# A retention and gated-recurrence layer: last sums inside a step, 32 products moved to TensorE, side work around two unit borders

## The chip, the cores and the metric

The kernel runs on all 8 cores of one Trainium2 chip. Each core computes 128 of the 1024 rows of the output and shares nothing with the others. The metric is the device time of the slowest core, in microseconds.

## The reference, cut to what matters

```python
cond = silu(c)
mod = cond @ w_ada + b_ada                       # w_ada is 2048 x 6144
shift, scale, gate = split(mod, 3)
h = layernorm(x) * (1 + scale) + shift           # x is 1024 x 2048
rq, rk, rv, rg, hq, hf, hi, hg = split(h @ w_in) # w_in is 2048 x 7168
ret = rmsnorm(retention(rq, rk, rv)) * silu(rg)  # 4 heads
hgo = rmsnorm(hgrn2(hq, hf, hi)) * w * silu(hg)  # 8 heads
y = concat(ret, hgo) @ w_out
out = layernorm(alpha * x + gate * y) * ln_w + ln_b
```

## The kernel before

**Products.** Each float32 matrix is split into a high part (ScalarE's copy, `w_hi`, L1076) and a low part (VectorE's subtraction, `w_lo`, L1503), and a product takes three matmuls: high x high, high x low, low x high. Weights arrive through a ring of 8 slots of 256 KB, in the order of `RING_STEPS`. SyncE issues every load of weights, in that one order, and waits before each until the slot's last user is done (L622).

**Load phase.** x is normalised and transposed (TensorE L687). The first 4096 columns of w_ada, shift and scale, come in 32 chunks of 1 MB (`ada(i)`, L570), four to a round, through four buffers; round j = 0 to 7 serves two of the 16 row blocks of h. VectorE's `ada_add(i)` multiplies the four [128 x 512] tiles of a chunk by one value of cond per partition and adds them into two accumulators (L1468 the first into each, L1472 the others). TensorE's `mod_sums(j)` then sums over partitions with 8 matmuls against a column of ones (16 records in the trace) into bank `aux`, VectorE's `mod_columns(j)` makes shift and scale of it (L1514, L1515), ScalarE forms two row blocks of h and their high parts (L1084, L1086), VectorE's `low_h(j)` their low parts (L1521), and with it `split_lo` makes the low parts of the weights of ring steps 2j and 2j + 1.

Unit 0 (hf 0) of the matmuls runs beside this: step kp uses row blocks 2kp and 2kp + 1, in an "all" half (`all_step`, 24 matmuls of 512 columns into bank group `main`) and an "early" half (`early_step`, 42 of 256 columns into the other banks). `mod_sums(kp + 2)` follows step kp, for kp 0 to 5. `ada_used` counts VectorE's products; a buffer is loaded again once its four are counted.

**Units.** After that come hq 0, hv 0, hf 1, hi 1, hf 2, hi 2, hf 3, hi 3, rk 0, rk 1, rg 2, rg 3 and the last unit g, each of 8 steps. At every step each engine has its own list of side work, written out by hand: `SIDE_JOBS` for TensorE (behind the step's matmuls, in banks sc0, sc1, aux), and the functions `chains` for ScalarE and VectorE. At step 0 the chain stands before the splits of that step, at the others behind them. The first columns of the next unit wait until a bank of `main` has been read (`bank_read`): for an hf unit by ScalarE's exponentials (`forget_exps`, L1227 and L1228), for an hi unit partly by VectorE (L1570).

The gate's 2048 columns of w_ada come in 64 "gate" ring steps, 16 to a block, one VectorE product each (`gate_add`, L1549, L1552); `gate_sum` sums a block on TensorE. Units hf 1 to rk 0 hold one gate step per step, hi 1 two.

Of the kernel before, what the change touches and what calls it, by code (L numbers as in the profile page):

```python
# [25 lines left out]
P = 128  # L26
# [13 lines left out]
W = 256  # L40
STEPS = 8
# [49 lines left out]
GATE_UNIT, GATE_BLOCKS = UNIT_NO["hf", 1], D // 512  # L91
GATE_STEPS = NK * GATE_BLOCKS

RING_STEPS, GATE_AT = [], {}
for _u, (_kind, _i, _all, _own) in enumerate(UNIT):
    if _u == LAST_OWN:
        continue
    if _kind == "g":
        for _k in range(NK):  # L100
            RING_STEPS += [("wa", _u, _k), ("wb", _u, _k)]
        continue
    for _kp in range(STEPS):
        if _all is not None:
            RING_STEPS.append(("all", _u, _kp))
        if _u == 0:
            RING_STEPS.append(("early", 0, _kp))
        if _own is not None:
            RING_STEPS.append(("own", _u, _kp))
        if _u in ALSO:  # L110
            RING_STEPS.append(("also", _u, _kp))
        if GATE_UNIT <= _u <= UNIT_NO["rk", 0]:
            _first = sum(len(gates) for gates in GATE_AT.values())
            GATE_AT[_u, _kp] = [_first + g for g in range(2 if _u == UNIT_NO["hi", 1] else 1)]
            RING_STEPS += [("gate", 0, g) for g in GATE_AT[_u, _kp]]
# [15 lines left out]
AT_STEP = [(u, n) for u, (kind, _, _, _) in enumerate(UNIT) for n in range(NK if kind == "g" else STEPS)]  # L131
START_SPLITS = 2 * STEPS + 6

# [85 lines left out]
for _u, _step, _jobs in (  # L220
        (0, 1, ("qturn",)), (0, 3, ("kturn0", "kturn1")), (0, 4, ("kturn2", "kturn3")),
        (0, 5, ("scores0",)), (0, 6, ("scores1", "hg_state")), (0, 7, ("hg_o",)), (1, 3, ("mix",))):
    for _job in _jobs:
        _side(UNIT_NO["hf", 1] + _u, _step, _job, 0)
# [47 lines left out]
def hymba_layer(nc, x, c, positions, core_tab, w_ada, b_ada, w_in, lb_logits, hg_norm_w, w_out, ln_w, ln_b, out):  # L272
# [178 lines left out]
    lb_ready, ln_ready = sem("lb_ready"), sem("ln_ready")  # L451
    ada_used = sem("ada_used")
    mod_done, mod_ready = sem("mod_done"), sem("mod_ready")
# [108 lines left out]
    def _(sp):  # L562
        def ada(i):

            if i >= ABUFS:
                sp.wait_ge(ada_used, 4 * (i - ABUFS + 1))
            k, j = 4 * (i % 4), i // 4
# [106 lines left out]
    def _(pe):  # L674
# [5 lines left out]
        def turn_x(t):  # L680
            pe.wait_ge(x_normed, t + 1)
            for b in range(4):
# [5 lines left out]
                last.then_inc(x_turned, 1)  # L688

        def mod_sums(j):  # L690

            pe.wait_ge(ada_used, 16 * (j + 1))
            if j:
                pe.wait_ge(mod_ready, j)
            else:
                pe.wait_ge(smalls_placed, 1)
            for c in range(4):
                for part in range(2):
                    last = mm(aux[:, W + 4 * j + c:W + 4 * j + c + 1], ada_sum[j % 2][part][:, c * P:(c + 1) * P],
                              ones[:, 0:1], start=(j == 0 and c == 0 and part == 0), stop=(part == 1))  # L700
            last.then_inc(mod_done, 1)

        for t in range(NT):
            turn_x(t)
            if t == SMALLS_AFTER:
                pe.wait_ge(smalls_in, 64)
                nc.tensor.transpose(sc0[:, 0:P], smalls[:], ident[:]).then_inc(smalls_turned, 1)
        mod_sums(0)
        mod_sums(1)

# [48 lines left out]
        def early_step(kp):  # L759
# [4 lines left out]
            for b, bank in enumerate((own, sc0, sc1, aux)):  # L764
                if b == 0 and kp == 0:
                    pe.wait_ge(smalls_placed, 1)
                elif b == 3:
                    pe.wait_ge(mod_ready, min(kp + 2, NK // 2))
                for ti in range(2 if b < 3 else 1):
# [199 lines left out]
        for u, (kind, i, all_col, own_col) in enumerate(UNIT):  # L969
# [25 lines left out]
            for kp in range(STEPS):  # L995
                if all_col is not None:
                    all_step(u, kp)
                if u == 0:
                    early_step(kp)
                if own_col is not None:  # L1000
                    own_step("own", u, kp)
                if u in ALSO:
                    own_step("also", u, kp)
                if u == 0 and kp < STEPS - 2:
                    mod_sums(kp + 2)
# [20 lines left out]
    def _(act):  # L1026
# [279 lines left out]
        def chains(u, n):  # L1306
# [16 lines left out]
            elif (kind, i) == ("hf", 1):  # L1323
# [8 lines left out]
                elif n == 6:  # L1332
                    copy_state("hg_state", 0)
                elif n == 7:
                    copy_o("hg_o", 0, 0)
            elif kind == "hi":
                hf_chain(i, n)
                if i == 1 and n == 0:
                    read_own(("hg", 0), g_raw[:])
                elif i == 1 and n == 1:  # L1340
                    gate_sigmoid(g_raw[:], ("hg", 0), 0)
                    head_rstd(0, 2)
                elif i == 1 and n == 3:
                    copy_mixed(0)
# [82 lines left out]
    def _(dve):  # L1427
# [31 lines left out]
        def ada_add(i):  # L1459
            dve.wait_ge(ada_loaded[i % ABUFS], 32 * (i // ABUFS + 1))  # L1460
            if i % 4 == 0 and i >= 8:
                dve.wait_ge(mod_done, i // 4 - 1)
            for kk in range(4):
                w, c_k = ada_in[i % ABUFS][:, kk, :], cond[:, 4 * (i % 4) + kk:4 * (i % 4) + kk + 1]
                no = 4 * i + kk
                acc = ada_sum[(i // 4) % 2][no % 2][:]
                if i % 4 == 0 and kk < 2:
                    ts(acc, w, c_k, None, ALU.mult).then_inc(ada_used, 1)  # L1468
# [54 lines left out]
        for j in range(1, NK // 2):  # L1523
            for i in range(4 * j, 4 * j + 4):
                ada_add(i)
                sooner = j == NK // 2 - 1
                if i == 4 * j + (0 if sooner else 1):
# [260 lines left out]
        def chains(u, n):  # L1788
# [5 lines left out]
            elif (kind, i) == ("hf", 1):  # L1794
# [10 lines left out]
                elif n == 6:  # L1805
                    select_scores(0, 1)
                elif n == 7:
                    head_squares(2, 0)
            elif kind == "hi":
                hf_chain(i, n)  # L1810
                if i == 1 and n == 2:
                    gate_heads(2, g_raw[:], 0)
# [312 lines left out]
```

## Time and profile before

| what | us |
|---|---|
| median of 3 runs (lowest, highest) | 928.42 (928.12, 932.54) |
| the profiled execution | 927.79 |
| span of its slowest core, core 1 | 926.0 |
| TensorE matmuls busy in the span | 837.1 (90%) |
| VectorE busy | 565.6 (61%) |
| ScalarE busy | 381.3 (41%) |
| GpSimd busy | 161.4 (17%) |

A share of busy time is a mean over stages with different limits; the rows below are read by stage. TensorE's matmul ends are modelled and matmuls overlap, so starts are more reliable than ends. The line L676 is a helper through which nearly all matmuls go; the tiles tell them apart.

### The profile page before, as it was taken

The numbers are of one execution on the slowest core, as the hardware profiler recorded it, in microseconds if no ns is written. First come the engines' busy times: TensorE is split into PE (matmuls) and PEld (weight loads), VectorE is DVE, ScalarE is ACT, GpSimd is POOL, SyncE is SP. The second block draws the span as 40 slices with busy tenths as digits, with TensorE's granted clock in tenths as the row PEclk, the third lists the DMA queues.
The fourth block names the chain that finished last, engine by engine and source line by source line (L and its number), as shares of the span: only waits on it lengthen the run. The fifth ranks groups of instructions, "written<-read, shape, count | busy, mean of one in ns | idle before, by whom it ended". The sixth has DMA issues, their size and how long they took to land. (4 is left out here: it accounts for less than half of the span.)

```text
span 926.0 us, 13480 instructions; the slowest of 8 cores (915.9 to 926.0 us)
## 1 busy us (share of the span) xinstructions
PE 837.1 (90%) x5297; PEld 761.1 (82%) x5297; DVE 565.6 (61%) x932; ACT 381.3 (41%) x626; POOL 161.4 (17%) x186
## 2 busy tenths in 40 slices
PE   2618998898999999999999999999998999999994
PEld 2517888797888998899988999999998888777862
DVE  5978888624743674434743256444739667774787
ACT  2623243429314631246322363225334546442761
POOL 0000000000410150000600005071510632300341
PEclk9867777788899999999999999999999999999996
DMA  9989999326443453334333434344358265532991
GB/s 285 293 238 276 288 283 297 94 79 194 136 129 100 138 138 102 113 107 135 103 103 111 129 111 127 93 138 148 103 142 267 70 181 166 156 122 69 284 331 66
DMA packets 129135, 149.27 MB, mean 161 GB/s; under 512 B 7960, under 2 KB 106608, under 8 KB 127664
## 3 DMA queue, kind: packets, MB, share of 16 engines
q1 hardware_dynamic: 127840, 144.90, 52.2%
q0 software_dynamic: 512, 3.41, 1.0%
q8 instruction: 42, 0.69, 0.3%
q10 hardware_dynamic: 720, 0.10, 0.1%
q14 instruction: 21, 0.17, 0.1%
HBM read 147.33 MB, written 1.05 MB: 160 GB/s over the span
## 5 line engine op out<-in xcount | busy, mean ns | idle before, releaser
L1503 DVE TENSOR_TENSOR w_low<-w_raw,w_high 128x512 fp32r<-128x512 f32 x240 | 178.8, 776 | 184.8 <-ACT w_high L1076 184.3
L1076 ACT ACTIVATE w_high<-w_raw 128x512 fp32r<-128x512 f32 x246 | 150.5, 629 | 254.7 <-DMA w_raw<-w_in 251.3
L676 PE MATMUL main<-w_high,h_hi 128*128 128x256 f32 x640 | 182.8, 286 | 1.9 <-ACT g_k L1228 1.5
L676 PE MATMUL main<-w_high,h_lo 128*128 128x256 f32 x640 | 181.1, 283 | 0.0
L676 PE MATMUL main<-w_low,h_hi 128*128 128x256 f32 x640 | 181.1, 283 | 0.0
L676 PEld LDWEIGHTS main<-w_high,h_hi 128*128 128x128 f32 x640 | 122.7, 192 | 2.2 <-issue 2.2
L676 PEld LDWEIGHTS main<-w_low,h_hi 128*128 128x128 f32 x640 | 122.8, 192 | 0.0
L676 PEld LDWEIGHTS main<-w_high,h_lo 128*128 128x128 f32 x640 | 122.7, 192 | 0.0
L676 PE MATMUL main<-h_hi,w_high 128*128 128x512 f32 x256 | 109.8, 429 | 3.7 <-DVE v_buf L1570 2.5
L676 PE MATMUL main<-h_lo,w_high 128*128 128x512 f32 x256 | 107.3, 419 | 0.0
L676 PE MATMUL main<-h_hi,w_low 128*128 128x512 f32 x256 | 106.9, 417 | 0.0
L2036 POOL COPY k_own<-g_k 128x128 f32<-128x128 f32 x8 | 4.4, 548 | 489.6 <-DVE g_s L1711 489.6
L1472 DVE SCALAR_TENSOR_TENSOR ada_sum<-ada_in,vecs,ada_sum 128x512 f32<-128x512 f32 x112 | 76.7, 746 | 20.1 <-DMA ada_in<-w_ada 19.9
L676 PE MATMUL own<-w_high,h_hi 128*128 128x256 f32 x240 | 69.8, 291 | 2.8 <-DVE w_low L1503 2.7
L676 PE MATMUL own<-w_low,h_hi 128*128 128x256 f32 x240 | 69.5, 290 | 0.0
L676 PE MATMUL own<-w_high,h_lo 128*128 128x256 f32 x240 | 69.5, 290 | 0.0
L676 PEld LDWEIGHTS main<-h_hi,w_high 128*128 128x128 f32 x256 | 53.3, 208 | 14.5 <-issue 2.6
L676 PEld LDWEIGHTS main<-h_hi,w_low 128*128 128x128 f32 x256 | 52.8, 206 | 11.8
L676 PEld LDWEIGHTS main<-h_lo,w_high 128*128 128x128 f32 x256 | 53.1, 207 | 10.1
L676 PEld LDWEIGHTS own<-w_high,h_hi 128*128 128x128 f32 x240 | 48.0, 200 | 5.0 <-DVE w_low L1503 3.7
L1084 ACT ACTIVATE lnx_t<-lnx_t,vecs 128x1024 f32<-128x1024 f32 x16 | 19.8, 1236 | 76.7 <-DVE vecs L1515 76.7
L676 PEld LDWEIGHTS own<-w_low,h_hi 128*128 128x128 f32 x240 | 48.1, 200 | 1.3
(327 smaller groups left out, 1633.0 us busy)
## 6 DMA issues: line engine op xcount, KB each, us to landing
w_raw<-w_in SPq DMA_DIRECT2D x224, 256.0 KB, 3.6
ada_in<-w_ada SPq DMA_DIRECT2D x64, 512.0 KB, 9.6
w_raw<-w_ada SPq DMA_DIRECT2D x64, 256.0 KB, 3.4
x_in<-x SPq DMA_DIRECT2D x8, 1024.0 KB, 17.2
ew_raw<-w_out SPq DMA_DIRECT2D x30, 256.0 KB, 9.9
x_raw<-x SPq DMA_DIRECT2D x16, 448.0 KB, 3.9
w_raw<-w_out SPq DMA_DIRECT2D x22, 256.0 KB, 8.7
xw_raw<-w_out SPq DMA_DIRECT2D x6, 256.0 KB, 8.3
```

Of the source, the lines that this page charges most:

```text
L676: return nc.tensor.matmul(*a, skip_group_check=True, **k)
L1076: fn(high_of(step), raw_of(step), ACT.Copy).then_inc(w_hi_ready, 1)
L1084: fn(lnx_t[:, k, :], lnx_t[:, k, :], ACT.Identity, bias=shift_t[:, k:k + 1], scale=scale1_t[:, k:k + 1])
L1472: stt(out=acc, in0=w, scalar=c_k, in1=acc, op0=ALU.mult, op1=ALU.add).then_inc(ada_used, 1)
L1503: tt(low_of(step), raw_of(step), high_of(step).bitcast(F32), ALU.subtract).then_inc(w_lo_ready["dve"], 1)
L2036: nc.gpsimd.tensor_copy(k_own[:, cc * P:(cc + 1) * P], g_k[:, cc, OWN])
```

## The change

Five edits.

1. `mod_sums(7)` stands between the all half and the early half of step 6 and no longer behind step 5.
2. VectorE's `mod_columns(5)` follows `ada_add(24)` instead of `ada_add(25)`, and `low_h(5)` with its two splits follows `ada_add(26)` instead of `ada_add(27)`: the order that round 7 had already.
3. Of chunks 0 to 7 VectorE multiplies three of the four tiles. The fourth goes through TensorE: four matmuls against a column of cond, into the same columns of `aux`, before that round's sums. SyncE's load waits for both engines.
4. The first copy of o out of bank sc0 (ScalarE) and its head squares (VectorE) move from the last step of hf 1 to step 0 of hi 1, on ScalarE behind the exponentials and the reads of `own`. TensorE's transposes "mix" and ScalarE's copy of them move from step 3 to step 4 of hi 1.
5. Steps 6 and 7 of hi 1 hold one gate step instead of two, and steps 2 and 3 of hf 2 two instead of one.

```diff
+GATE_TWICE = [(UNIT_NO["hi", 1], _kp) for _kp in range(6)] + [(UNIT_NO["hf", 2], _kp) for _kp in (2, 3)]
-            GATE_AT[_u, _kp] = [_first + g for g in range(2 if _u == UNIT_NO["hi", 1] else 1)]
+            GATE_AT[_u, _kp] = [_first + g for g in range(2 if (_u, _kp) in GATE_TWICE else 1)]
+PE_CHUNKS = 8
+def on_dve(i):
+    return 3 if i < PE_CHUNKS else 4
+def dve_products(i):
+    return 4 * (i + 1) - min(i + 1, PE_CHUNKS)
-        (0, 5, ("scores0",)), (0, 6, ("scores1", "hg_state")), (0, 7, ("hg_o",)), (1, 3, ("mix",))):
+        (0, 5, ("scores0",)), (0, 6, ("scores1", "hg_state")), (0, 7, ("hg_o",)), (1, 4, ("mix",))):
 # SyncE, ada(i)
-                sp.wait_ge(ada_used, 4 * (i - ABUFS + 1))
+                sp.wait_ge(ada_used, dve_products(i - ABUFS))
+                if i - ABUFS < PE_CHUNKS:
+                    sp.wait_ge(ada_pe_used, i - ABUFS + 1)
 # TensorE
+        def mod_product(i):
+            j, part = i // 4, i % 4
+            if i == 0:
+                pe.wait_ge(smalls_placed, 1)
+                pe.wait_ge(cond_ready, 1)
+            elif part == 0:
+                pe.wait_ge(mod_ready, j)
+            pe.wait_ge(ada_loaded[i % ABUFS], 32 * (i // ABUFS + 1))
+            k = 4 * part + 3
+            for c in range(4):
+                last = mm(aux[:, W + 4 * j + c:W + 4 * j + c + 1], ada_in[i % ABUFS][:, 3, c * P:(c + 1) * P],
+                          cond[:, k:k + 1], start=(i == 0 and c == 0), stop=False)
+            last.then_inc(ada_pe_used, 1)
-            pe.wait_ge(ada_used, 16 * (j + 1))
+            pe.wait_ge(ada_used, dve_products(4 * j + 3))
-        mod_sums(0)
-        mod_sums(1)
+        for j in range(2):
+            for part in range(4):
+                mod_product(4 * j + part)
+            mod_sums(j)
-                if u == 0:
+                if u == 0 and kp == STEPS - 2:
+                    mod_sums(NK // 2 - 1)
+                    early_step(kp)
+                elif u == 0:
                     early_step(kp)
-                if u == 0 and kp < STEPS - 2:
+                if u == 0 and kp < STEPS - 3:
                     mod_sums(kp + 2)
 # ScalarE, chains (VectorE moves head_squares(2, 0) in the same way)
-                elif n == 7:
-                    copy_o("hg_o", 0, 0)
                 if i == 1 and n == 0:
                     read_own(("hg", 0), g_raw[:])
+                    copy_o("hg_o", 0, 0)
-                elif i == 1 and n == 3:
+                elif i == 1 and n == 4:
                     copy_mixed(0)
 # VectorE
-            for kk in range(4):
+            for kk in range(on_dve(i)):
-                sooner = j == NK // 2 - 1
+                sooner = j >= NK // 2 - 2
```

## Rows read from the trace of the kernel before

**Rows 1.** Cores: span from first to last instruction, mean granted TensorE clock.
```profile
core 1: 926.0 us, clock 0.927
core 2: 924.5 us, clock 0.932
```

**Rows 2.** Core 1, busy time of each engine in stages.
```profile
core 1: us, PE busy (x) PEld busy (x) DVE busy (x) ACT busy (x) POOL busy (x), PEclk, DMA share, GB/s
44.00:56.00 12.00, 2.48 (x19) 2.25 (x18) 9.80 (x21) 4.37 (x10) 0.00 (x0) 0.78 0.58 162
76.00:170.00 94.00, 89.33 (x470) 80.17 (x471) 79.45 (x127) 34.03 (x36) 0.00 (x0) 0.76 0.96 283
350.00:850.00 500.00, 493.14 (x3345) 455.50 (x3344) 274.15 (x445) 199.91 (x330) 108.46 (x120) 0.99 0.42 127
```

**Rows 3.** Core 1, TensorE in order of time, load phase: start, duration, what.
```profile
40.94 5.54 PE L687 MATMUL main<-ident,x_in 128*128 128x128 f32 x32 [1.19 <-DVE x_in L1485]
...
72.64 3.57 PE L676 MATMUL aux<-ones,ada_sum 128*128 128x1 f32 x16 [12.41 <-DVE ada_sum L1472]
...
155.01 2.30 PE L676 MATMUL aux<-ones,ada_sum 128*128 128x1 f32 x16 [1.75 <-DVE ada_sum L1472]
157.88 0.79 PE L676 MATMUL main<-h_hi,w_high 128*128 128x512 f32 x1 [0.57 <-DVE w_low L1503]
174.15 3.41 PE L676 MATMUL aux<-ones,ada_sum 128*128 128x1 f32 x16 [2.97 <-DVE ada_sum L1472]
```

**Rows 4.** Core 1, VectorE in order of time, load phase.
```profile
48.57 8.03 DVE L1472 SCALAR_TENSOR_TENSOR ada_sum<-ada_in,vecs,ada_sum 128x512 f32<-128x512 f32 x12
...
59.27 2.74 DVE L1472 SCALAR_TENSOR_TENSOR ada_sum<-ada_in,vecs,ada_sum 128x512 f32<-128x512 f32 x4 [0.55 <-DMA ada_in<-w_ada]
...
147.56 2.74 DVE L1472 SCALAR_TENSOR_TENSOR ada_sum<-ada_in,vecs,ada_sum 128x512 f32<-128x512 f32 x4
152.22 2.74 DVE L1472 SCALAR_TENSOR_TENSOR ada_sum<-ada_in,vecs,ada_sum 128x512 f32<-128x512 f32 x4 [1.91 <-DMA ada_in<-w_ada]
154.87 2.35 DVE L1521 TENSOR_TENSOR h_lo<-lnx_t,h_hi 128x1024 fp32r<-128x1024 f32 x2
...
158.35 0.87 DVE L1468 TENSOR_SCALAR ada_sum<-ada_in,vecs 128x512 f32<-128x512 f32 x2
...
170.16 1.28 DVE L1503 TENSOR_TENSOR w_low<-w_raw,w_high 128x512 fp32r<-128x512 f32 x2
```

**Rows 5.** Core 1, loads that SyncE issues (chunk 4, first half of chunk 8).
```profile
45.54 0.92 SPq L570 DMA_DIRECT2D ada_in<-w_ada  x2
...
61.51 0.92 SPq L570 DMA_DIRECT2D ada_in<-w_ada  x1
```

**Rows 6.** Core 2, VectorE in order of time: chunk 27.
```profile
153.64 2.74 DVE L1472 SCALAR_TENSOR_TENSOR ada_sum<-ada_in,vecs,ada_sum 128x512 f32<-128x512 f32 x4 [0.17 <-DMA ada_in<-w_ada]
```

**Rows 7.** Core 1, one step of hf 1 early and late, and step 6 of unit 0.
```profile
219.57:227.47 7.90, 7.90 (x38) 6.85 (x37) 3.50 (x6) 7.83 (x14) 0.00 (x0) 0.81 0.23 72
259.08:266.16 7.08, 7.08 (x39) 5.98 (x37) 3.86 (x6) 1.90 (x3) 0.00 (x0) 1.00 0.47 138
177.60:181.30 3.70, 3.70 (x9) 2.93 (x10) 2.46 (x5) 3.37 (x3) 0.00 (x0) 0.50 0.00 0
```

**Rows 8.** Core 1, TensorE in order of time, unit hi 1 and the start of hf 2.
```profile
289.68 0.36 PE L676 MATMUL main<-w_high,h_hi 128*128 128x256 f32 x1 [1.54 <-ACT g_k L1228]
...
315.68 0.38 PE L883 MATMUL sc<-ident,o_buf 128*128 128x128 f32 x2
317.44 1.02 PE L676 MATMUL aux<-ones,gate_acc 128*128 128x1 f32 x8 [1.38 <-DVE gate_acc L1552]
...
348.90 0.77 PE L676 MATMUL main<-h_hi,w_high 128*128 128x512 f32 x1 [2.46 <-DVE v_buf L1570]
```

**Rows 9.** Core 1, ScalarE: the first copy of o.
```profile
288.17 0.38 ACT L1190 ACTIVATE o_buf<-sc 128x256 f32<-128x256 f32 x1 [6.39 <-PE sc L676]
```

**Rows 10.** Core 1, VectorE: two gate products ahead of the read into v_buf.
```profile
346.55 1.60 DVE L1552 SCALAR_TENSOR_TENSOR gate_acc<-w_raw,vecs,gate_acc 128x512 f32<-128x512 f32 x2
```

**Rows 11.** Core 1, the chain that ended last: its one long DMA piece.
```profile
886.97 17.21 DMA w_raw<-w_out
```

More of the change, by code:

```diff
@@ L451, in hymba_layer @@
     lb_ready, ln_ready = sem("lb_ready"), sem("ln_ready")
-    ada_used = sem("ada_used")
+    ada_used, ada_pe_used = sem("ada_used"), sem("ada_pe_used")
     mod_done, mod_ready = sem("mod_done"), sem("mod_ready")
@@ L688, in turn_x @@
                 last.then_inc(x_turned, 1)
+        def mod_product(i):
[11 more added lines that the diff above has]
+            last.then_inc(ada_pe_used, 1)
         def mod_sums(j):
-            pe.wait_ge(ada_used, 16 * (j + 1))
+            pe.wait_ge(ada_used, dve_products(4 * j + 3))
             if j:
                 pe.wait_ge(mod_ready, j)
-            else:
-                pe.wait_ge(smalls_placed, 1)
             for c in range(4):
@@ L699, in mod_sums @@
                     last = mm(aux[:, W + 4 * j + c:W + 4 * j + c + 1], ada_sum[j % 2][part][:, c * P:(c + 1) * P],
-                              ones[:, 0:1], start=(j == 0 and c == 0 and part == 0), stop=(part == 1))
+                              ones[:, 0:1], start=False, stop=(part == 1))
             last.then_inc(mod_done, 1)
@@ L767, in early_step @@
                 elif b == 3:
-                    pe.wait_ge(mod_ready, min(kp + 2, NK // 2))
+                    pe.wait_ge(mod_ready, kp + 2 if kp < STEPS - 2 else NK // 2)
                 for ti in range(2 if b < 3 else 1):
@@ L1462, in ada_add @@
                 dve.wait_ge(mod_done, i // 4 - 1)
-            for kk in range(4):
+            first = dve_products(4 * (i // 4) - 1) if i >= 4 else 0
+            for kk in range(on_dve(i)):
                 w, c_k = ada_in[i % ABUFS][:, kk, :], cond[:, 4 * (i % 4) + kk:4 * (i % 4) + kk + 1]
-                no = 4 * i + kk
-                acc = ada_sum[(i // 4) % 2][no % 2][:]
-                if i % 4 == 0 and kk < 2:
+                no = (dve_products(i - 1) if i else 0) + kk
+                acc = ada_sum[(i // 4) % 2][(no - first) % 2][:]
+                if no - first < 2:
                     ts(acc, w, c_k, None, ALU.mult).then_inc(ada_used, 1)
@@ L1806, in chains @@
                     select_scores(0, 1)
-                elif n == 7:
-                    head_squares(2, 0)
             elif kind == "hi":
                 hf_chain(i, n)
-                if i == 1 and n == 2:
+                if i == 1 and n == 0:
+                    head_squares(2, 0)
+                elif i == 1 and n == 2:
                     gate_heads(2, g_raw[:], 0)
```

## The prediction

> **What bounds the kernel now.** I began with the span and clock of each core: core 1 is the slowest, 926.0 us, core 2 next [rows 1]. The profiled execution took 927.79 us, so 1.8 us lie around the span, and it stands 0.6 us under the median of the runs, 928.42. I work on core 1 and look at core 2 where the two differ.
>
> The busy times by stage [rows 2] show three regimes. From 350 to 850 us TensorE is busy 493 of 500 us: it is the bound, and what the change does earlier is only handed on. From 76 to 170 us two things are nearly full, the DMA engines (share 0.96) and TensorE (89.3 of 94 us). From 44 to 56 us the DMA share is only 0.58, so the stream of w_ada has a hole of about 12 x 0.42 = 5.0 us. The chain of waits has one more DMA piece, 17.21 us of w_out near the end [rows 11]; those loads are issued when TensorE is done with earlier tiles, so they should move with it.
>
> Then TensorE's timeline in the load phase [rows 3]: it waits for VectorE's sums 1.75 us at 155.01 and 2.97 us at 174.15. A set of last sums (16 records) takes 2.30 us at 155.01, and 3.41 to 3.57 us after the longer waits. VectorE's timeline [rows 4] says why 174.15: chunk 30's products are followed by the low rows of h, then by the split at 170.16 of step 6's weights, and only then come chunk 31's products. TensorE meanwhile had step 6's weights and rows at about 170.8, but its next job was the sum.
>
> Last, TensorE's waits from 280 to 350 us [rows 8]: 1.54 us for ScalarE's read of a bank, 1.38 us for gate block 0's sum, 2.46 us for VectorE's read into v_buf.
>
> **Part 1, last sums inside step 6.** TensorE ends step 5 at 174.15 - 2.97 = 171.18. It now goes straight to the "all" half of step 6, whose split was ready at 170.8 [rows 4]. Before, step 6 started at 174.15 + 3.41 = 177.56, that is 6.38 us later. The sums are still owed, 2.30 us at the uninterrupted rate: gain 4.1 us. What follows them (columns, ScalarE's two rows of h, VectorE's two low rows) is needed only by step 7's second part; the "early" half of step 6 and most of step 7 stand in front. If that cover were gone the whole 6.38 - 2.30 would be lost again.
>
> **Part 2, low rows sooner in round 6.** This part costs. VectorE's chunk 26 ends at 147.56 + 2.66 = 150.2 (four products, 0.66 us each); chunk 27 had landed at 152.22 after 1.91 us of waiting [rows 4]. Low rows and two splits, which take from 154.87 to the next chunk's start at 158.35, 3.5 us, now go between: 1.91 us of them hide in the DMA wait, and the sums of round 6, still behind step 4 on TensorE, come about 1.5 us later. Step 5 had itself waited until 157.88 for its split [rows 3], which is now long done; so step 5 starts at 155.01 + 1.5 + 2.30 = 158.8, 0.9 us later. On core 2 VectorE had waited only 0.17 us for chunk 27 [rows 6], so nearly all of the 3.5 us shows there, about 2.7 us at step 5. I take 0.9 us, bounds 0.9 and 2.7.
>
> **The clock in both.** At 177.6 the granted clock was 0.50 for 3.7 us, against 0.81 around it [rows 7]: 3.7 x (1 - 0.50/0.81) = 1.4 us lost. The long wait moves from round 7 to round 6 (1.75 + 1.5 = 3.2 us, as long as the 2.97 that went before that cold stretch), and so, I think, does the cold stretch. I charge 0.5 us, bounds a gain of 1.4 and a loss of 1.4 + 1.1 (sums at 3.41 in place of 2.30). By the Trainium skill, "TensorE: Matmul & The Clock Gate", on the HAM clock gate, the array is throttled by default and a quiet stretch throttles it again. That reading would put round 6's stall at the full loss of this paragraph; it stands beside the first rival.
>
> Parts 1 and 2 with the clock: 4.1 - 0.9 - 0.5 = 2.7 us. This is time at clock 0.81, and the clock rises to 1.00 later; a step of 36 matmuls takes 7.90 us at 0.81 and 7.08 at 1.00 [rows 7]. If the rise stays where it is in time, 2.7 x 7.08/7.90 = 2.4 us are left. The same page's note on a peak-current limiter says that a die with three dense cores stays at 13/16 of the clock while the load lasts; the trace agrees on the level and not on the duration, and by the rule 2.7 us would be left.
>
> **Part 3, 32 products on TensorE.** VectorE drops one product in four of chunks 0 to 7, 0.66 us each by 8.03 us for twelve [rows 4]. TensorE has nothing else to do there: it idles 12.41 us before 72.64 [rows 3]. But a buffer is now freed by both. Chunk 4's load was issued at 45.54 [rows 5]; TensorE ends its transposes at 46.48 [rows 3], and a product is 8 records, half of 2.30, so 1.2 us: chunk 4 is issued at about 47.7, 2.2 us late. Chunk 5's waited for VectorE's chunk 1, done at 48.57 + 2.66 = 51.2, which is now 0.66 us sooner; its data then follow chunk 4's without a second hole. The hole is moved and joined, about as long. Later, product 4 waits for the first columns, which VectorE makes after chunk 5's products (landed 59.27 [rows 4]), and takes 1.8 us cold (half of 3.57): 59.27 + 2.0 + 0.2 + 1.8 = 63.3 in place of the 61.51 at which chunk 8 was issued [rows 5]. Chunks 5 to 7, 3.1 MB queued after chunk 4, take 11 us at 283 GB/s [rows 2] and cover that. I take 0, bounds a gain of 1.5 (two VectorE products and a shorter hole) and a loss of 4.0 (2.2 + 1.8).
>
> **Part 4, copy of o after the exponentials.** ScalarE waited 6.39 us in front of the first copy of o until 288.17, and only then began the exponentials that free TensorE's bank [rows 9]. The bank's matmuls were done before; moved behind, the exponentials hide under TensorE's last matmuls of the unit, and the 1.54 us go. ScalarE's sum of work is the same, and the next ring splits, behind it in order, had some microseconds' slack; so had VectorE's head squares, moved with it. But the transposes of "mix" at 315.68 stood in front of the 1.38 us wait for the gate sum [rows 8] and cost nothing; a step later they cost their 0.3 us, while that wait stays. Gain 1.54 - 0.3 = 1.2 us; bounds 0 (a split comes late) and 1.54.
>
> **Part 5, gate blocks spread.** VectorE did two gate products (1.60 us) at 346.55, just before the read into v_buf for which TensorE waited 2.46 us [rows 8, 10]. One of the two goes to the next unit: 0.8 us. The ring also holds one slot less per step, so the load behind which that work stood comes a little sooner. I take 1.2 us, bounds 0.8 and 2.46. In the next unit VectorE has the room: TensorE is the bound [rows 2].
>
> **Sum.** 2.4 + 0 + 1.2 + 1.2 = 4.8 us: 927.79 - 4.8 = 923.0 by its own time, 923.6 by the median. Tell-apart bound: 0.5%, 4.6 us, is about what a measurement of this kernel can tell from no change, so the forecast lies on that edge.
>
> **Rivals.**
> - Round 6 eats part 1. Core 2's waits say it can: penalty 2.7, cold loss 2.5, so parts 1 and 2 give 4.1 - 5.2 = -1.1, and the whole 1.2 + 0.8 - 1.1 = 0.9 us, 927.5. With the half of it, 925.5. For it: core 2 was second slowest. Against: core 1 has the DMA wait as cover.
> - All goes well: the cold stretch is gone (+1.4), part 5 removes its whole wait, the w_ada stream gains 1.5: 4.1 - 0.9 + 1.4 = 4.6, + 1.5 + 1.54 + 2.46 = 10.1 us, 918.3. Against: it needs every bound at once; half-way is 921.
> - Hidden anyway: the last loads of w_out [rows 11] start by time, not by TensorE's progress. Then 928.4. Against: their issue is queued behind waits on TensorE.
> - Slower: TensorE as a gate on the buffers. If product 0 runs cold too (1.8 us, chunk 4 is 2.8 us late) and each of the four refills behind product 4 stops the stream for 1.8 us, the load phase is 2.8 + 7.2 = 10.0 us longer, and 928.4 + 10.0 - 4.8 = 933.6. It decides from a loss of 4.8 us on, and past 9.4 us it is slower by 0.5%; the 3.1 MB queued speak against it.
>
> **How the numbers follow.** Forecast with its own bounds (921.5 to 925) 0.40; round 6 eats it (925 to 928) 0.25; all goes well (under 921.5) 0.15; hidden anyway 0.10; slower 0.10, of which a little stays within 0.5%. Faster by over 0.5% is below 923.8: 0.15 and somewhat over two thirds of 0.40, together 0.45. Slower by over 0.5% is above 933.1 or near it: 0.07. The rest, 0.48, is no change. The range runs from 919 (half-way to the best case and a little more) to 929 (hidden, with the spread of the runs).
>
> **What would show it.** Right: TensorE's wait of 2.97 us before the last sums is gone, and step 6's 512-column matmuls start about 171 to 173 us; a longer wait before the sums of round 6 (3 us in place of 1.75); the first matmul of unit hi 1 without a wait for ScalarE; a wait of about 1.6 us still in front of gate sum 0; a wait for v_buf of about 1 us. Chunk 4's load is issued near 47.7 us, chunk 8's near 63. Wrong: a DMA share under 0.9 between 62 and 76 us, last sums later than 180 us, or ring splits that TensorE waits for at the start of unit hi 1.

## The result and the profile after

The kernel after takes 0.9898 [0.9861, 0.9934] of the time of the kernel before, measured in 15 executions of each: faster by 1.0%, or 9.5 us (6.1 to 12.9) on the 928.42 us of the prediction, which puts it at 918.9. (The ratio is of undisturbed executions; the plain medians, 936.30 and 927.17 us, hold others too.) A second comparison on another chip gave 0.9893 [0.9848, 0.9938]. I had forecast 4.8 us. The direction held, and so did the mechanisms of edits 1, 2, 4 and 5; what I had wrong is the clock and the worth of edit 3. The gain is about twice as large as forecast, and the time lies on the lower edge of the range.

The profiled execution after took 920.39 us. Its view of the cores:

```profile
core 1: 907.4 us, clock 0.958
core 6: 918.6 us, clock 0.930
```

In the execution before, cores 0 to 5 ran at a granted clock of 0.81 for about 140 us, from 83 to 87 us on, and cores 6 and 7 did not. After, cores 6 and 7 did (about 150 us, from 101 us on), the other six not. So core 1 of before must be held against core 6 of after, which stayed at 0.81 for about as long: 926.0 and 918.6 us. Core 1 against core 1, 18.6 us apart, would count the clock as a gain of the change.

Core 6 after, busy times by stage (start to end, engines, granted clock, DMA share, GB/s), for [rows 2]:

```profile
core 6: us, PE busy (x) PEld busy (x) DVE busy (x) ACT busy (x) POOL busy (x), PEclk, DMA share, GB/s
44.00:56.00 12.00, 6.83 (x55) 6.75 (x55) 10.21 (x22) 3.65 (x9) 0.00 (x0) 0.79 0.66 174
76.00:170.00 94.00, 87.91 (x471) 78.73 (x471) 78.54 (x124) 34.57 (x36) 0.00 (x0) 0.78 0.95 283
350.00:850.00 500.00, 491.55 (x3357) 454.01 (x3356) 277.29 (x452) 201.68 (x334) 108.93 (x120) 1.00 0.43 129
```

The stages have the same limits as before, and the hole in the stream from 44 to 56 us is still there: 174 GB/s where it was 162. TensorE's timeline of the load phase on core 6 (start, duration, what, idle time before it), for [rows 3]:

```profile
46.26 3.63 PE L691 MATMUL aux<-vecs,ada_in 128*128 128x1 f32 x32
54.60 3.57 PE L691 MATMUL aux<-ones,ada_sum 128*128 128x1 f32 x16 [4.71 <-DVE ada_sum L1505]
62.58 6.99 PE L691 MATMUL aux<-vecs,ada_in 128*128 128x1 f32 x32 [4.40 <-DVE vecs L1548]
69.58 3.57 PE L691 MATMUL aux<-ones,ada_sum 128*128 128x1 f32 x16
73.02 0.77 PE L691 MATMUL main<-h_hi,w_high 128*128 128x512 f32 x1
...
155.21 2.30 PE L691 MATMUL aux<-ones,ada_sum 128*128 128x1 f32 x16
157.38 0.53 PE L691 MATMUL main<-h_hi,w_high 128*128 128x512 f32 x1
...
169.64 0.55 PE L691 MATMUL main<-h_hi,w_high 128*128 128x512 f32 x1
```

Step 6's first 512-column matmul stands at 169.64, where core 1 had it at 177.56 (174.15 + 3.41): 7.9 us sooner. That splits into 0.5 us (step 5 starts at 157.38 for 157.88), 1.0 us (step 5 takes 12.3 us for 13.3, because the clock stays at 0.81 in it, where core 1 before had a stretch at 0.50, as the views below show), and the 6.4 us of waiting and sums that stood between steps 5 and 6. The last sums themselves now stand at 176.1, between the halves of step 6, and nothing waits for them. A stretch at a granted clock of 0.50 is called cold in what follows. The clock at the start of step 5, behind round 6's sums, and then around the last sums:

```profile
157.38:160.90 3.52, 3.52 (x15) 2.94 (x16) 2.90 (x7) 2.51 (x3) 0.00 (x0) 0.81 1.00 305
176.70:180.20 3.50, 3.50 (x28) 3.50 (x28) 1.43 (x4) 1.60 (x2) 0.00 (x0) 0.81 0.27 75
```

0.81 in both: on this core neither place is cold. Before, both were, and that there were two is what I had not looked at. Core 1 before, behind the sums of round 6:

```profile
157.00:159.00 2.00, 1.43 (x6) 1.14 (x6) 2.00 (x5) 0.00 (x0) 0.00 (x0) 0.56 1.01 304
159.00:161.00 2.00, 2.00 (x7) 1.57 (x6) 1.70 (x6) 0.28 (x1) 0.00 (x0) 0.53 1.00 309
161.00:163.00 2.00, 2.00 (x9) 1.70 (x8) 2.00 (x4) 1.93 (x3) 0.00 (x0) 0.81 1.02 328
```

In the mean over the eight cores, TensorE was at 0.50 for 2.6 us between 150 and 168 us and for 7.3 us between 168 and 195 us before; after, for 5.1 us and 0.0.

The second edit's wait in front of round 6's sums depends on the core: none on core 6, 3.5 to 4.5 us on cores 0 to 5, here 4.33 us on core 0 (0 before).

```profile
152.43 3.25 PE L691 MATMUL aux<-ones,ada_sum 128*128 128x1 f32 x16 [4.33 <-DVE ada_sum L1505]
```

VectorE and SyncE on core 6: chunks 6 and 7, then the low rows of round 6 with the splits and chunk 27 behind them, for [rows 4]; and the issue of the loads of chunk 4 and of chunk 8, for [rows 5]:

```profile
63.44 2.08 DVE L1505 SCALAR_TENSOR_TENSOR ada_sum<-ada_in,vecs,ada_sum 128x512 f32<-128x512 f32 x3 [0.92 <-DMA ada_in<-w_ada]
67.45 2.07 DVE L1505 SCALAR_TENSOR_TENSOR ada_sum<-ada_in,vecs,ada_sum 128x512 f32<-128x512 f32 x3 [1.93 <-DMA ada_in<-w_ada]
...
148.95 2.35 DVE L1554 TENSOR_TENSOR h_lo<-lnx_t,h_hi 128x1024 fp32r<-128x1024 f32 x2
151.22 1.29 DVE L1536 TENSOR_TENSOR w_low<-w_raw,w_high 128x512 fp32r<-128x512 f32 x2
152.43 2.73 DVE L1505 SCALAR_TENSOR_TENSOR ada_sum<-ada_in,vecs,ada_sum 128x512 f32<-128x512 f32 x4
```

```profile
47.30 11.09 SPq L585 DMA_DIRECT2D ada_in<-w_ada  x8
...
64.52 11.90 SPq L585 DMA_DIRECT2D ada_in<-w_ada  x8
```

Chunk 4 goes out at 47.30 (45.54 on core 1 before; 47.7 forecast) and chunk 8 at 64.52 (61.51; 63 forecast). Chunk 7 is nevertheless multiplied from 67.45 on, where core 1 had it at 69.85; this is taken up below.

ScalarE, TensorE and VectorE around the two unit borders on core 6, for [rows 9], [rows 8] and [rows 10]:

```profile
278.50 0.60 ACT L1260 ACTIVATE g_s<-main 128x512 f32<-128x512 f32 x1
...
284.84 0.39 ACT L1223 ACTIVATE o_buf<-sc 128x256 f32<-128x256 f32 x1 [0.23 <-PE sc L691]
```

```profile
305.04 0.38 PE L691 MATMUL main<-w_high,h_hi 128*128 128x256 f32 x1 [0.81 <-DVE w_low L1536]
313.37 1.53 PE L691 MATMUL aux<-ones,gate_acc 128*128 128x1 f32 x8 [1.60 <-DVE gate_acc L1585]
```

```profile
343.73 0.74 DVE L1585 SCALAR_TENSOR_TENSOR gate_acc<-w_raw,vecs,gate_acc 128x512 f32<-128x512 f32 x1
344.39 1.28 DVE L1603 COPY v_buf<-main 128x512 f32<-128x512 f32 x2
```

The exponentials now run while TensorE is still at other matmuls, so the 1.54 us are gone, on all eight cores. The wait for the gate sum has stayed (1.60 us, forecast 1.6). The 0.81 us in front of 305.04 is a wait for a ring split, a sign of being wrong by the prediction; but it comes on three cores only (0.19 to 0.81 us), and kernels without edit 4 have such waits there too (up to 1.29 us with edit 1 alone). One gate product, not two, stands before the read into v_buf, and TensorE's wait for it has gone on six cores and is 0.39 and 0.69 us on two, where it was 1.16 to 2.46 us on all eight. The long piece of w_out in the chain that ended last is still there:

```profile
879.64 18.30 DMA ew_raw<-w_out
```

It took 17.21 us before [rows 11] and moved with TensorE.

### The profile page after: what moved, and what is told of

Same layout as the page of the kernel before. It is cut to its first block and busy times, and to the rows that moved or that the text cites. A ratio compares the mean times of both kernels' runs of the same rounds, so it can differ in the third digit from the quotient of the medians.

```text
span 918.6 us, 13609 instructions; the slowest of 8 cores (898.4 to 918.6 us)
## 1 busy us (share of the span) xinstructions
PE 845.9 (92%) x5361; PEld 771.6 (84%) x5361; DVE 560.8 (61%) x924; ACT 383.5 (42%) x626; POOL 162.2 (18%) x186
## 3 DMA queue, kind: packets, MB, share of 16 engines
q0 software_dynamic: 512, 3.41, 1.0%
## 5 line engine op out<-in xcount | busy, mean ns | idle before, releaser
L1505 DVE SCALAR_TENSOR_TENSOR ada_sum<-ada_in,vecs,ada_sum 128x512 f32<-128x512 f32 x104 | 71.5, 746 | 22.0 <-DMA ada_in<-w_ada 21.8
```

What stands on the lines that cost most here:

```text
L1505: stt(out=acc, in0=w, scalar=c_k, in1=acc, op0=ALU.mult, op1=ALU.add).then_inc(ada_used, 1)
```

## The experiments

The time of a kernel is that of its slowest core, and its interval is 2 to 4 us wide to either side; several edits here are worth less. So each run was also read by milestones in TensorE's timeline of its profiled execution, averaged over the cores that had no long stretch at 0.81: the start of the first step of unit 0, the first transposes of k in unit hf 1 (step 3), and the stretches from there to gate sum 0 and on to gate sum 1. The standard deviation between cores is 1 to 2 us for the first step and 2 to 4 us for hf 1, so the mean at hf 1 is good to about 1 us and a difference of two to about 1.5; for the stretches it is 0.2 to 0.6 and 0.7 to 2.0 us. Edits are numbered as the parts of the prediction. The kernel before is not in the table, as six of its cores had the long stretch; the kernels without edits 1 to 3 stand in for it.

| kernel | first step | hf 1 | to gate sum 0 | to gate sum 1 | ratio |
|---|---|---|---|---|---|
| edit 4 | 75.8 | 243.5 | 65.4 | 90.2 | 0.9998 [0.9973, 1.0023] |
| edit 5 | 75.8 | 242.1 | 66.8 | 87.6 | 1.0008 [0.9975, 1.0040] |
| chunk 8 held by one chunk | 75.2 | 242.1 | 66.9 | 89.0 | 0.9974 [0.9933, 1.0015] |
| chunk 8 later | 73.4 | 240.7 | 67.3 | 89.3 | 1.0010 [0.9983, 1.0037] |
| edit 3 | 73.1 | 241.1 | 66.9 | 90.6 | 0.9998 [0.9966, 1.0031] |
| edit 1 | 74.6 | 237.7 | 67.1 | 89.9 | 0.9946 [0.9923, 0.9968] |
| edits 1, 2 | 75.8 | 240.7 | 67.8 | 90.2 | 0.9967 [0.9936, 0.9999] |
| edits 1, 4, 5 | 75.6 | 237.1 | 65.6 | 88.8 | 0.9921 [0.9884, 0.9958] |
| edits 1, 2, 4, 5 | 75.3 | 237.5 | 65.2 | 87.8 | 0.9896 [0.9859, 0.9933] |
| edits 1, 4, 5, chunk 8 later | 73.7 | 236.5 | 65.4 | 88.0 | 0.9879 [0.9850, 0.9908] |
| edits 1, 3, 4, 5 | 72.9 | 235.1 | 65.4 | 88.0 | 0.9892 [0.9846, 0.9937] |
| all five, again | 72.4 | 235.8 | 65.2 | 87.4 | 0.9893 [0.9848, 0.9938] |

The spans of all eight cores in every execution are on record too, and their mean is steadier than the slowest of them. Taken over the executions that the ratios use, each kernel against its own control, with two standard errors, the gain in us is:

| kernel | mean over the cores |
|---|---|
| edit 1 | 4.4 ± 1.3 |
| edits 1, 2 | 3.0 ± 1.5 |
| edit 3 | 1.1 ± 1.0 |
| edit 4 | 0.0 ± 1.0 |
| edit 5 | 1.2 ± 1.5 |
| chunk 8 later | 0.2 ± 1.3 |
| edits 1, 4, 5 | 7.4 ± 1.2 |
| edits 1, 4, 5, chunk 8 later | 10.5 ± 0.9 |
| edits 1, 2, 4, 5 | 8.6 ± 2.0 |
| edits 1, 3, 4, 5 | 10.5 ± 1.7 |
| all five, again | 9.4 ± 2.4 |

**Edit 1 alone.**

```
-                if u == 0:
+                if u == 0 and kp == STEPS - 2:
+                    mod_sums(NK // 2 - 1)
+                    early_step(kp)
+                elif u == 0:
                     early_step(kp)
...
-                if u == 0 and kp < STEPS - 2:
+                if u == 0 and kp < STEPS - 3:
```

> The kernel before with edit 1 alone: the last sums stand between the two halves of step 6. Theory A (what the changed kernel's trace shows): the wait in front of the last sums goes whole, and with it the stretch at clock 0.50 that followed it, because the sums then stand between two halves full of matmuls. Step 6 starts about 6.5 to 7 us sooner, near 170 us, the sums take 1.7 to 2.3 us, and unit hq starts about 6 us sooner: total 5 to 6 us less, ratio near 0.994. Theory B (as predicted): 4.1 us, and a cold stretch stays somewhere in the load phase, so about 3.5 us, ratio 0.996. Sums of round 6 unchanged at about 154 us in both.

Measured 0.9946, that is 5.0 us (3.0 to 7.1), the only single edit whose time shows by itself. Core 0, around round 6 and around the last sums:

```profile
156.30:160.00 3.70, 3.67 (x9) 2.90 (x10) 3.31 (x8) 0.84 (x1) 0.00 (x0) 0.50 1.02 302
172.00:176.00 4.00, 4.00 (x24) 3.45 (x23) 0.70 (x2) 0.00 (x0) 0.00 (x0) 1.00 0.01 4
175.00:178.40 3.40, 3.40 (x31) 3.36 (x30) 1.43 (x4) 1.18 (x1) 0.00 (x0) 1.00 0.32 77
```

```profile
175.09 1.84 PE L676 MATMUL aux<-ones,ada_sum 128*128 128x1 f32 x16
```

The sums take 1.84 us in place of the 3.41 of core 1 before, with no wait, at full clock, and TensorE stays busy through that stretch. No core of this run has any time at 0.50 between 168 and 195 us. In the eight profiled executions with this edit that holds for 63 of 64 cores (2.1 us on the other); in the six without it the mean is 5.5 to 7.3 us per core. The cold stretch of round 6 was in both kinds. A little of the cold comes back later: between 195 and 235 us 13 of those 64 cores have a cold stretch of 3.4 to 10.2 us (three with edit 1 alone, six with edits 1 and 2), and 1 of the 48 without the edit; in the mean it is 1.1 us per core, about 0.5 us of time at 1.00. The milestone at hf 1 holds it already.

**Edits 1 and 2.** Beside edit 1:

```
-                sooner = j == NK // 2 - 1
+                sooner = j >= NK // 2 - 2
```

> The kernel before with edits 1 and 2: last sums inside step 6, and round 6's low rows and splits before chunk 27's products. Theory A: round 6's sums come about 3 us later than with edit 1 alone (near 157 in place of 154 us, with a wait of 3 to 4 us in front), and a cold stretch follows them; step 6 starts 2 to 3 us later than with edit 1 alone, and of its 5 to 6 us only 2 to 4 are left. Theory B (as predicted for core 1): 0.9 us later. A third possibility, that edit 2 gains because it frees VectorE in round 7, would show step 6 sooner than with edit 1 alone.

**All but edit 2** (the line above undone in the kernel after).

> The changed kernel without edit 2: round 6's low rows and splits again behind chunk 27's products. Theory A (edit 2 costs 2 to 3 us and uses up what edit 3 gave): round 6's sums come near 151.5 in place of 154 us, with a wait of 0 to 2 us in front instead of 3 to 4.5; step 6 starts 1.5 to 2.5 us sooner than in the changed kernel (less than the 3 us, since its own weights and rows become the bound), and the ratio to the changed kernel is 0.997 to 0.999. Theory B (edit 2 pays back in round 7, where VectorE starts chunk 28 sooner): step 6 not sooner than in the changed kernel, ratio 1.000 or above.

The ratios, 0.9967 beside 0.9946 and 0.9892 beside 0.9893, do not resolve edit 2. The milestone at hf 1 comes 3.0 us later with it beside edit 1 alone (of which 1.2 stand at the first step already, in front of anything that the edit changes), 0.4 later beside edits 1, 4, 5, and 0.7 later beside all the others (1.1 with the first profile of the kernel after, 236.7, in the mean): about 1.5 us of loss, where 0.9 was forecast. No view shows a gain from it.

**Edit 3 alone** (the lines of the diff that belong to `mod_product`, `on_dve`, `dve_products` and `ada_pe_used`; nothing else).

> The kernel before with edit 3 alone: a quarter of the products of chunks 0 to 7 on TensorE. Theory A: TensorE does product 0 warm in 0.9 us, so chunk 4 is issued only about 1 us later and not 2.2; chunk 8 is issued 2 to 3 us later than before, chunk 7 lands about 3 us sooner (66.5 in place of 69.9), step 0 starts 3 us sooner (72.5 in place of 75.9), and this holds to round 6 (sums near 151 in place of 154 us). Total 2.5 to 3 us less, ratio 0.997. Theory B: the stream is bound by the DMA engines, so the 3 us of step 0 are gone by round 6, total 0 to 0.5 us, ratio 1.000.

The time does not move by anything measurable (0.9998), the milestones do: the first step 2.5 us sooner than in the three kernels with before's load phase (75.6), hf 1 1.5 us sooner. TensorE on core 3, then VectorE's chunk 7 and SyncE's chunk 8 on the same core:

```profile
45.76 3.63 PE L690 MATMUL aux<-vecs,ada_in 128*128 128x1 f32 x32
54.12 3.58 PE L690 MATMUL aux<-ones,ada_sum 128*128 128x1 f32 x16 [4.72 <-DVE ada_sum L1502]
61.60 6.99 PE L690 MATMUL aux<-vecs,ada_in 128*128 128x1 f32 x32 [3.90 <-DVE vecs L1545]
```

```profile
66.53 2.08 DVE L1502 SCALAR_TENSOR_TENSOR ada_sum<-ada_in,vecs,ada_sum 128x512 f32<-128x512 f32 x3 [1.03 <-DMA ada_in<-w_ada]
```

```profile
63.54 10.27 SPq L584 DMA_DIRECT2D ada_in<-w_ada  x8
```

Four products take 3.63 us right behind the transposes, 0.9 us each, and up to 1.75 us each at 0.50. Core 3 before, for comparison, chunk 8's issue and chunk 7's products:

```profile
61.45 14.43 SPq L570 DMA_DIRECT2D ada_in<-w_ada  x8
```

```profile
70.02 2.74 DVE L1472 SCALAR_TENSOR_TENSOR ada_sum<-ada_in,vecs,ada_sum 128x512 f32<-128x512 f32 x4 [3.73 <-DMA ada_in<-w_ada]
```

Chunk 7 is waited for in both, and lands 3.5 us sooner where chunk 8 is issued 2.1 us later. Either the later load does that, or the work taken from VectorE.

**All but edit 3** (the kernel before with edits 1, 2, 4 and 5).

> The changed kernel without edit 3: all products on VectorE. Theory A (edit 3 gives 2 to 3 us that last): step 0 near 75.8 in place of 72.5 us, round 6's sums near 157, step 6 near 172, first key transposes of hf 1 2 to 3 us later than in the changed kernel; ratio to before 0.993 to 0.994. Theory B (the stream is bound by the DMA engines, so edit 3 gives nothing): the same time as the changed kernel.

0.9896: in time the products on TensorE are not to be seen here either. At hf 1 the kernel stands at 237.5, 1.3 us behind the two profiles with them (235.8 and 236.7).

**Chunk 8 held back by one chunk, nothing else.**

```
-                sp.wait_ge(ada_used, 4 * (i - ABUFS + 1))
+                sp.wait_ge(ada_used, 4 * (i - ABUFS + 1) + (4 if i == 2 * ABUFS else 0))
```

> The kernel before with one wait changed: the load of chunk 8 waits until VectorE is done with chunk 5 and not only with chunk 4, so it and all loads behind it on the queue are issued 2 to 3 us later. Nothing is left out. Theory A (edit 3's gain in the load phase comes from a later chunk 8, which leaves the DMA engines to chunk 7): chunk 7's products start near 67 in place of 69.9 us and step 0 2 to 3 us sooner, although no product has moved. Theory B (the gain comes from VectorE's and TensorE's shared products, which free buffers sooner): step 0 as before (75.8 us) or later, and the stream loses 1 to 2 us by round 6.

This tested nothing. SyncE had two loads of w_in before chunk 8 in its order, and chunk 5 was done by the time they were out: chunk 8 was issued at 60.0 to 62.7 us, as without the wait (59.4 to 62.9). The ratio, 0.9974 [0.9933, 1.0015], says no more.

**Chunk 8 later, nothing else.** The same line with 5 for 4, so that it waits for VectorE's first product of chunk 6.

> The kernel before with one wait made longer: the load of chunk 8 is issued only when VectorE has done its first product of chunk 6, about 64 us, in place of 59.4 to 62.9 us. (An earlier hold by one chunk moved nothing: chunk 8's load stood behind two loads of w_in anyway, and was issued at 60.0 to 62.7 us.) Theory A (the third edit's gain comes from the order of the loads: a later refill leaves the DMA engines to chunk 7): chunk 7's products start at 66.3 to 68.4 us on most cores, as with the third edit, in place of 69.1 to 71.3, and the first step of unit 0 starts 1.5 to 2.5 us sooner than 75.7; ratio 0.998 to 1.000. Theory B (the gain is the work taken from VectorE, six products before chunk 7): chunk 7's products stay at 69 to 70 us, the first step starts at 75.7 us or later, and the load phase ends no sooner than before; ratio 1.000 to 1.003.

Core 3, SyncE, then VectorE:

```profile
64.81 10.64 SPq L570 DMA_DIRECT2D ada_in<-w_ada  x8
```

```profile
68.13 2.74 DVE L1472 SCALAR_TENSOR_TENSOR ada_sum<-ada_in,vecs,ada_sum 128x512 f32<-128x512 f32 x4 [1.37 <-DMA ada_in<-w_ada]
```

Chunk 7 starts at 66.3 to 69.0 us on the seven cores where its row can be told apart, the first step at 73.4 (edit 3: 73.1), the sums of round 6 at 152.7 (152.7), hf 1 at 240.7 (241.1). Not one product was moved to TensorE. The stream of the two kernels on core 3, before and then with the later load:

```profile
60.00:64.00 4.00, 0.00 (x0) 0.00 (x0) 2.22 (x6) 2.13 (x2) 0.00 (x0) 0.50 1.05 320
64.00:66.00 2.00, 0.00 (x0) 0.00 (x0) 2.00 (x4) 1.93 (x3) 0.00 (x0) 0.50 1.02 295
70.00:74.00 4.00, 1.19 (x6) 1.19 (x6) 3.98 (x6) 1.26 (x2) 0.00 (x0) 0.50 0.79 236
```

```profile
60.00:64.00 4.00, 0.00 (x0) 0.00 (x0) 1.08 (x4) 2.82 (x3) 0.00 (x0) 0.50 0.95 283
64.00:66.00 2.00, 0.00 (x0) 0.00 (x0) 1.98 (x3) 1.67 (x2) 0.00 (x0) 0.50 0.64 202
70.00:74.00 4.00, 3.07 (x15) 3.07 (x15) 4.00 (x6) 0.21 (x1) 0.00 (x0) 0.50 1.04 314
```

With the later load the stream has a hole (share 0.64 from 64 to 66 us) and is full afterwards; before it is full while chunk 7 is on its way, partly with chunk 8's data, and has its hole at 70 to 74 us. So up to hf 1 the later load gives nearly all that edit 3 gives, and the theory of the saved work falls.

The landings show which part of chunk 7 was late. A chunk is two loads, and on core 3 the first half of chunk 7 lands at 63.5 us before and at 64.0 with the later load; its second half, issued at 56.5 in both, lands at 70.0 and at 68.1. The first half of chunk 8, issued at 61.5 before, lands at 68.3, ahead of it. That is so on 51 of the 64 cores of the eight profiles with the load at its old place, and on none of the 48 cores with a later one (chunk 8 later, or edit 3). By the Trainium skill, "DMA: Bandwidth & Descriptors", on queues, rings and completion order, the descriptors of one ring are consumed in ring order, but a later one may finish its write before an earlier one. The trace agrees, with 68.3 before 70.0 us. That chunk 8's data takes time on the DMA engines from chunk 7's second half is my reading of these landings; no run isolates it.

In the time the gain does not show: 1.0010, and 0.2 ± 1.3 us in the mean over the cores, less than the 1.9 us at hf 1. Beside edits 1, 4 and 5 it seems to (next to last run below).

**Edit 4 alone.** `copy_o("hg_o", 0, 0)` from hf 1's step 7 behind `read_own` in hi 1's step 0, `head_squares(2, 0)` likewise, "mix" and `copy_mixed(0)` one step later.

> The kernel before with edit 4 alone: first copy of o and head squares at step 0 of hi 1, mix one step later. The wait of 1.54 us at the start of unit hi 1 goes on every core; the wait before gate sum 0 grows from 1.38 to about 1.6 to 1.75 us. Both theories: 1.2 us less, which the time can hardly tell (ratio 0.9987), so the waits in the trace decide. A rival: a ring split comes late in unit hi 1 and TensorE waits up to 1 us for VectorE there, total 0.

The stretch to gate sum 0 falls to 65.4 us; in kernels without the edit it is 66.8 to 67.8 (mean 67.1), in the seven profiles with it 65.1 to 65.6 (65.3). That is 1.8 us, in every run. But the "mix" transposes stood inside this stretch, 1.8 us in front of gate sum 0 [rows 8], and now stand in the next one: on core 1 of this run gate sum 0 starts at 309.06 us and the transposes at 317.99. So both stretches have to be added: 157.0 us in the five kernels with neither edit 4 nor 5, 155.6 with edit 4 alone, 154.4 with edit 5 alone, 153.3 in the six with both. Edit 4 is worth 1.4 us by itself and 1.1 beside edit 5. At the end nothing of it shows: 0.9998, and 0.0 ± 1.0 us in the mean over the cores. Where it is lost when the edit stands alone, no run shows.

**Edit 5 alone.**

```
+GATE_TWICE = [(UNIT_NO["hi", 1], _kp) for _kp in range(6)] + [(UNIT_NO["hf", 2], _kp) for _kp in (2, 3)]
...
-            GATE_AT[_u, _kp] = [_first + g for g in range(2 if _u == UNIT_NO["hi", 1] else 1)]
+            GATE_AT[_u, _kp] = [_first + g for g in range(2 if (_u, _kp) in GATE_TWICE else 1)]
```

> The kernel before with the fifth edit alone: the second gate block of each pair moved from steps 6 and 7 of unit hi 1 to steps 2 and 3 of hf 2. Theory A (a read of v_buf stood behind the two gate products): TensorE's wait for v_buf at the start of hf 2 falls from 1.2 to 2.5 us to under 0.4 us, and the stretch from gate sum 0 to gate sum 1, 89.3 to 90.5 us in kernels without this edit, becomes 1.5 to 2.8 us shorter; the time falls by 1.5 to 2.5 us, a ratio of about 0.998. Theory B (the two products only change places, and the ring of weights sets the pace of hf 2): the stretch stays at 89 us or more and the wait comes back in front of another step of hf 2; ratio 1.000.

VectorE on core 1, one product before the read; TensorE's next matmul follows at 335.31 us:

```profile
333.83 0.74 DVE L1553 SCALAR_TENSOR_TENSOR gate_acc<-w_raw,vecs,gate_acc 128x512 f32<-128x512 f32 x1
334.49 1.28 DVE L1571 COPY v_buf<-main 128x512 f32<-128x512 f32 x2
```

From gate sum 0 to gate sum 1: 89.0 to 90.6 us without the edit (mean 89.9), 87.4 to 88.8 with it (87.9). That is 2.0 us; over both stretches, which leaves out what edit 4 moves between them, it is 2.6 alone and 2.3 beside edit 4. TensorE's wait for v_buf is gone on seven cores and 0.19 us on one. The time does not resolve it (1.0008, and 1.2 ± 1.5 us in the mean over the cores).

**Edits 1, 4 and 5.**

> The kernel before with edits 1, 4 and 5: the last sums between the two halves of step 6, the copy of o behind the exponentials, the gate blocks spread; the low rows of round 6 and all products of chunks 0 to 7 stay where they were. Theory A (the edits add up, each in its own stretch): 5.8 us at the first transposes of hf 1 from edit 1, 1.6 us from there to gate sum 0 from edit 4, 2.3 us to gate sum 1 from edit 5, 9.7 us together, a ratio of 0.989 to 0.991, so that this short version takes nearly all of what the whole change gives. Theory B (the products on TensorE are needed, since the slowest core is the one whose load phase ends last): the ratio stays at 0.993 or above, and the core with the largest span is one whose first step starts at 75 us or later.

0.9921, 7.3 us (3.9 to 10.7), between the two theories. Of the first theory's 5.8, 1.6 and 2.3 us the milestones give 5.5, 1.5 and 1.1. Cores 0 and 1 still waited for the read, by 1.80 and 1.00 us; core 0 is the slowest of that profile (914.5 us):

```profile
340.40 0.47 PE L677 MATMUL main<-h_hi,w_high 128*128 128x512 f32 x1 [1.80 <-DVE v_buf L1573]
```

**Edits 1, 4, 5 and the later load of chunk 8.**

> The kernel before with edits 1, 4 and 5 and the later load of chunk 8 of the run before, without a product on TensorE and without the sooner low rows. Theory A (the third edit is worth only what the order of the loads is worth): the milestones are those of the whole change without its second edit, namely the first step of unit 0 at 72.5 to 73.5 us, the first transposes of hf 1 at 234.5 to 236.5, gate sum 1 at 388 to 390, and the ratio is 0.987 to 0.992, as for the whole change. Theory B (the products on TensorE give something of their own, later than the first chunks): the first transposes of hf 1 come at 237 us or later, as with edits 1, 4 and 5 alone (237.1), and the ratio is 0.992 or above.

The ratio, 0.9879 [0.9850, 0.9908], is at least as low as that of the whole change; hf 1 at 236.5 lies at the upper end of the first theory. In the mean over the cores it gains 10.5 ± 0.9 us, where edits 1, 4 and 5 without the later load gain 7.4 ± 1.2 (on another chip, each against its own control). The milestones show only 0.6 us of this at hf 1 and 1.6 at gate sum 1, so that comparison is not firm. This version has one new constant in one wait in place of `mod_product` and its semaphore. The intervals do not tell which of the two is faster.

**The whole change again**, on the chip of the runs without edits 2 and 3.

> The changed kernel again, on the chip of the three runs beside it, as their control. Both theories: ratio 0.989 to 0.993; step 0 near 72.5 us, round 6's sums near 154, step 6 near 169.5, first key transposes of unit hf 1 near 237 us on cores at clock 1.00.

0.9893, so the first result repeats.

## Why the prediction was right in direction and short by half

In us; the measured values are differences of the milestone means above: edit 1 from 242.6 (the three kernels with before's load phase) to 237.4 (two kernels), edit 2 as the mean of 3.0, 0.4 and 1.1, edit 3 as the mean of 1.5, 2.3 and 1.3, edits 4 and 5 over both stretches, as the mean of alone and beside the other.

| term | forecast | measured |
|---|---|---|
| part 1, with the clock, at full clock | 3.2 | 5.2 |
| part 2 | -0.8 | -1.5 |
| part 3 | 0 | 1.7 |
| part 4 | 1.2 | 1.3 |
| part 5 | 1.2 | 2.4 |
| sum | 4.8 | 9.1 |

(Parts 1 and 2 were 4.1 - 0.5 and 0.9, times 7.08/7.90.) The measured sum agrees with the 9.5 us of the ratio, and the stretch from gate sum 1 to the last unit is nearly the same in all profiles (312.9 to 314.3 us, 315.9 in the one of edits 1 and 2). But that each small term reaches the end in full is not shown. The gains of edits 1, 3, 4 and 5 taken alone, in the mean over the cores, add up to 6.7 us (± about 2.4), and together they give 10.5 ± 1.7. Only edit 1 has a time of its own that shows clearly; for the others the cause is shown at the wait or the milestone, and the size at the end only for all together.

**Part 1.** The wait and the sums were right: TensorE goes from step 5 straight into step 6, the sums cost only their own short time, and nothing waits for what follows them. The place forecast for step 6, 171 to 173 us, was late; it is 169.64.

**The clock, the step that failed.** I let the cold stretch move from round 7 to round 6, "a gain of 1.4 and a loss" as bounds, and charged 0.5. But it had nowhere to move: core 1 already ran at 0.53 to 0.56 behind round 6's wait of 1.75 us. The stretch after the last sums went (5.5 to 7.3 us per core at 0.50 without edit 1, none on 63 of 64 cores with it), round 6's was there in both, and only about 1.1 us per core came back later, between 195 and 235 us. The term should have been the whole +1.4 at clock 0.81, and more at 1.00, where 0.50 costs a half of the time and not 0.38 of it; in eleven of the fourteen profiled executions no core had a long stretch at 0.81 there. I worked the rows of one core in one execution at 0.81 and carried them over with the ratio 7.08/7.90, which makes every term smaller, where this one grows.
**Part 2.** Right in sign and near in size; edit 2 is the one that should be left out, if any, though no time resolves it. The rival "round 6 eats part 1" had its place right, a wait of 4.33 us on core 0 and 3.47 on core 1, but its cold loss was one that before paid too.

**Part 3.** Both delays were foreseen (chunk 4 at 47.30 for 47.7, chunk 8 at 64.52 for 63), and so was their cover. The first products cost 0.9 us each and not 1.2, since they run behind transposes at a clock of 1.00. What failed is that a late load of chunk 8 was taken for a cost only, bounded by a loss of 1.8 us. The runs show the opposite: without the early load of chunk 8 the second half of chunk 7, for which VectorE waits, lands about 2 us sooner. The rival that ended slower needed the stream to stop at each refill; on core 6 the share from 76 to 170 us is 0.95 (0.96 on core 1 before), and from 62 to 76 us it is 0.91, above the 0.9 that was named as a sign of being wrong.

**Part 4.** Right in mechanism and size as far as gate sum 1: the wait of 1.54 us went on every core, the moved "mix" costs its own 0.4 us in the next stretch, and 1.3 is left of the 1.2 forecast. That the kernel with this edit alone is not faster at its end (0.0 ± 1.0 us) was not foreseen and stays open.

**Part 5.** I took 1.2 of bounds 0.8 and 2.46; six cores of the kernel after lost the whole wait. The product that I kept as remaining cost stands before the read still, but on those cores TensorE no longer waits behind it, where I had expected about 1 us of wait.

Of the rivals "all goes well", 918.3 us at a chance of 0.15, is what came nearest: no cold stretch, a gain in the stream, both waits gone. I had called it a case that needs every bound at once. But three of the five sizes came out at or beyond their favourable bound (part 1 with the clock, parts 3 and 5). That the time still fell inside the range is partly luck: it lies on its edge, and part 3's gain was in no term of the sum. "Hidden anyway" is ruled out: the end came with TensorE's progress in every run.

## What to carry to other kernels

Before moving a cost from one place to another in a forecast, look whether the other place already pays it; a cold stretch that is there in both kernels is no term of the sum. When a job moves across a milestone, read the stretches on both sides of it together. A job that waits for a late engine and is needed only much later belongs between two full blocks of work: it saves the wait, its own slow run, and the cold stretch behind it. And when a consumer waits for one load of several in flight, try to issue the next load later before adding bandwidth or moving work; here one constant did what 32 moved products did up to hf 1, and the kernel with it and edits 1, 4 and 5 shows no loss against the whole change.

## What was not expected of the hardware

- A load issued 3 us later (3.4 on core 3) let the load before it, on the same queue, land about 2 us sooner, although the later issue left a hole in the stream (202 GB/s from 64 to 66 us for 295). Of two halves of a chunk issued 0.4 us apart, one landed 6.5 us behind the other, and behind a load issued 5 us later.
- The stretch at clock 0.81 fell on cores 0 to 5 in one execution and on cores 6 and 7 in another, for 140 to 150 us each; of the twelve other profiled executions one had it so early and long, on cores 6 and 7 again (185 us). Four others had it only in pieces of up to 35 us before 200 us and in some more behind 676 us, and seven not at all. It was worth about 8 us at hf 1 within one execution (244.3 on the two cores with it, 236.7 on the six without).
